# Head mix directly behind the next pair's scores, filling projections behind both

### What is the reference?

```python
def dilated_group(q, k, v, window, dil):
    ...
    s = jnp.einsum("bhrnqe,bhrnke->bhrnqk", qs, kb) * (e ** -0.5)
    ...
    s = jnp.where(valid, s, -jnp.inf)
    mx = jnp.max(s, axis=-1, keepdims=True)
    p = jnp.exp(s - mx)
    den = jnp.sum(p, axis=-1)
    o = jnp.einsum("bhrnqk,bhrnke->bhrnqe", p, vb) / den[..., None]
```

### What does the change do?

In the loop over the four pairs, `mix(pr - 1)` moves from behind the filling part to directly behind the scores of pair `pr`; the filling part now follows the mix and stands directly ahead of `turn_p(pr)`. For pair 0 of a group, which has no mix, the order is as before. The last part of a group (fill, mix of pair 3, fill) is also as before. No instruction is added or removed, and the other engines' programs are the same.

```diff
                 for pr in range(4):
                     scores(pr)
-                    fill()
                     if pr:
                         mix(pr - 1)
-                    elif opening:
+                    fill()
+                    if opening and pr == 0:
                         pe.wait_ge(sem("at_proj"), taken_up)
                     turn_p(pr)
```

### What did one profiled run look like?

One profiled execution on the slowest core, in us unless ns is written; L12 is line 12 of the kernel. 1 busy time (PEld: TensorE's weight loads), 2 busy tenths in 40 slices (PEclk: granted clock), 3 DMA queues, 4 the chain that ended last, 5 costly groups with the idle time before them and its releaser, 6 DMA issues.

```text
span 1644.3 us, 25079 instructions
## 1 busy us (share of the span) xinstructions
PE 1552.6 (94%) x10678; PEld 1034.0 (63%) x10678; DVE 476.5 (29%) x928; ACT 264.5 (16%) x667; POOL 78.1 (5%) x142
## 2 busy tenths in 40 slices
PE   9999999998989899999999998898999999999999
PEld 7855655555555576455556555554788778758874
DVE  4951000000000313440000000000445887245652
ACT  1020000000000112210000000001232343312331
POOL 0000000000000000000000000000000432101120
PEclk9999999999999999999999999999999999999999
DMA  9689999999999952499999999999343233333420
GB/s 387 270 326 373 422 428 428 428 426 430 428 427 426 424 201 102 152 422 409 427 429 426 430 427 428 428 427 426 155 154 128 91 141 110 146 108 149 154 103 26
DMA packets 38661, 502.50 MB, mean 306 GB/s; under 512 B 4288, under 2 KB 4544, under 8 KB 6208
## 3 DMA queue, kind: packets, MB, share of 16 engines
q1 hardware_dynamic: 38016, 499.42, 73.8%
q0 software_dynamic: 576, 2.10, 0.3%
HBM read 500.45 MB, written 1.05 MB: 305 GB/s over the span
## 4 chain that ended last, share of the span: by engine, by line
PE 77%; DMA 13%; DVE 6%; ACT 2%; issue 2%; SPq 0%; DVEq 0%; ACTq 0%
PE ps L903 12%; PE ps L926 10%; PE ps L1363 10%; DMA ring<-in_expert_up 9%; PE ps L766 8%; PE ps L989 7%; PE ps L798 6%; PE ps L882 4%; PE ps L948 4%; DMA ring<-in_expert_down 3%; DVE arena L2334 2%; PE ps L1320 2%; PE ps L1148 2%; PE ps L1169 2%; PE ps L831 1%
## 5 line engine op out<-in xcount | busy, mean ns | idle before, releaser
L903 PE MATMUL ps<-x_tok,tables_sb 128*128 128x256 f32 x1216 | 302.6, 392 | 0.0
L903 PEld LDWEIGHTS ps<-x_tok,tables_sb 128*128 128x128 f32 x1216 | 218.6, 189 | 102.5 <-issue 78.0
L926 PE MATMUL ps<-ring,arena 128*32 128x256 f32 x3968 | 238.6, 382 | 31.5 <-DMA ring<-in_expert_up 22.5
L926 PEld LDWEIGHTS ps<-ring,arena 128*32 128x32 f32 x3968 | 118.7, 109 | 140.3 <-issue 31.0
L766 PE MATMUL ps<-spare,ring 128*128 128x256 f32 x768 | 167.1, 380 | 1.1 <-DVE spare L2211 1.1
L2450 DVE TENSOR_TENSOR arena<-arena,ps 128x128 f32<-128x128 f32 x64 | 18.4, 288 | 498.3 <-ACT arena L1813 498.3
L766 PEld LDWEIGHTS ps<-spare,ring 128*128 128x128 f32 x768 | 145.5, 190 | 21.5 <-DVE spare L2211 1.3
L989 PE MATMUL ps<-ring,arena 128*32 128x512 f32 x928 | 113.5, 605 | 20.2 <-ACT arena L1808 11.3
L1363 PE MATMUL ps<-ring 128*128 128x256 f32 x480 | 110.5, 383 | 0.0
L1363 PEld LDWEIGHTS ps<-ring 128*128 128x128 f32 x480 | 89.5, 190 | 16.7 <-issue 4.6
L798 PE MATMUL ps<-ring,arena 128*128 128x512 f32 x224 | 98.6, 595 | 1.1 <-DVE arena L2386 0.6
(11 more groups left out here) (314 smaller groups left out, 1384.6 us busy)
## 6 DMA issues: line engine op xcount, KB each, us to landing
ring<-in_expert_up SPq DMA_DIRECT2D x124, 2048.0 KB, 20.7
ring<-in_stream SPq DMA_DIRECT2D x43, 2048.0 KB, 8.1
ring<-in_expert_down SPq DMA_DIRECT2D x42, 2048.0 KB, 24.5
ring<-in_expert_down SPq DMA_DIRECT2D x32, 1024.0 KB, 22.9
arena<-in_expert_up SPq DMA_DIRECT2D x4, 2048.0 KB, 11.6
arena<-in_expert_down SPq DMA_DIRECT2D x2, 2048.0 KB, 12.4
tables_sb<-in_expert_down SPq DMA_DIRECT2D x2, 2048.0 KB, 9.8
spare<-in_expert_down SPq DMA_DIRECT2D x2, 2048.0 KB, 10.2
```

Of the source, the lines that this page charges most:

```text
L903: pe.matmul(ps[:, b, 0:TOK], ident, x[:, 0, 0:TOK], start=True, stop=True, skip_group_check=True)
L926: ins = pe.matmul(ps[q * SLOTS:(q + 1) * SLOTS, 4 + e % 2, 0:TOK] .rearrange("p (g n) -> p g n", g=2), xg[:, 4 * half + k, e * SLOTS:(e + ...
```

### What were the times without the change?

| | |
|---|---|
| time, median of 3 | 1646.4 us |
| span of the profiled execution | 1644.3 us |
| TensorE matmuls busy | 1552.6 us (94%) |
| VectorE busy | 476.5 us (29%) |
| ScalarE busy | 264.5 us (16%) |
| DMA, share of 16 engines (main queue) | 73.8% |
| TensorE's share of the chain that ended last | 77% |

### What was expected?

The prediction took TensorE to bound the kernel where the change acts and up to the end. Its terms of added waiting summed to 6.2 us, giving a forecast of 1652.3 us, between 1648.5 and 1656.

### What happened to the run time?

About level: a run takes 0.36% more time than it did.

The changed kernel takes 1652.13 us, the median of six runs (1649.90 to 1656.62), against 1646.54 us for the kernel before in the same comparison (1646.02 to 1648.14). The ratio is 1.0036, with a 95% interval from 1.0024 to 1.0049. The change makes the kernel slower by 5.6 us.

What follows compares the result with a forecast made beforehand.

Steps and rivals of the forecast that it cites:

- Almost no idle time to remove: Last third of the kernel: transpositions wait on exponentials only 0.8 us together, both at first pairs, where the order is unchanged.
- The largest exposed waits: Group 0, mixes of pairs 0 and 2: copies end after the next scores, leaving TensorE idle 0.6 and 2.2 us.
- pair 1 of group 1: Mix of this pair: the copy ends at 1381.27, the scores at 1380.97, so 0.3 us of idle TensorE.
- the slip of VectorE's corner work with the filling: Group 1, round of pair 1's copy: VectorE's corner moves later with the filling, about another 0.7 us.
- 0.6 us for pairs 0 and 2 of group 1: Group 1, pairs 0 and 2: these may add 0.6 us.
- 0.8 us for group 3: Group 3, built like group 1: estimated to add 0.8 us.
- 0.4 us for groups 2 and 4: Groups 2 and 4, whose VectorE is nearly free: estimated to add 0.4 us together.
- The estimate of 0.6 us for the fourth transposition of group 0: Group 0: VectorE's corner addition in the masking chain waits for the later filling, 0.6 us more at this transposition.
- What it adds is an earlier deadline: At each moved mix, only the next scores, about 1 us, hide both copies; any later copy becomes idle TensorE.
- It also removes no instruction: Whole change: no instruction is removed, and the mix costs what it cost.
- The way to the other side: Copies and VectorE's work slide forward, only the first exposed wait counts: stays at 1647 us; chance 0.17 within 0.2%.

### Why was the prediction right, and which of its terms were off?

The forecast was 1652.3 us, in a range from 1648.5 to 1656, with 0.80 on slower by over 0.2%. Measured were 1652.13 us. The direction and the main mechanism, idle TensorE ahead of a mix whose copy is late, hold. That the time is met to 0.2 us is partly luck: a term of 1.64 us was missing, and it was offset by waits that were estimated 0.63 us too high in all and by a gain of 0.88 us that was not foreseen. Also, the terms add up to 6.2 us, which on 1646.4 us makes 1652.6 us; nothing accounts for the 0.3 us down to the forecast.

**The main cause.** The change puts each mix directly behind the next pair's scores. That shortens the time that the copies of the transposed probabilities have, from a filling of 4 to 7 us plus the scores to the scores alone, about 1 us. In group 0 ScalarE's copy of pair 2 is queued behind the root of the next group's query norms, and TensorE stood idle for 2.26 us ahead of the mix. Directly behind that, the granted clock was 0.50 for the 3 us from 1343.50 to 1346.50, and the time from the mix to the next transposition was 9.70 us, 1.64 us more than at full clock. Moving this one mix alone made the stretch of the attention groups 3.79 us longer, of 6.33 us for the whole change; the other fourteen alone made it 2.40 us longer. With the change kept and both engines' copies of pair 2 put ahead of the norm work, the wait was 0.24 us, the clock stayed at 1.00, the stretch was 3.39 us shorter than in the changed kernel, and the kernel took 1649.45 us, where the kernel before took 1647.20 us on the same chip.

**"Almost no idle time to remove" was right, with one row misread.** TensorE's waits on the exponentials ahead of a transposition were 0.8 us in the last third before and 0.8 us after. The prediction put both of them at first pairs, where the order does not change. The larger one stands at the third pair of group 4, whose scores start at 1598.53, and so in the changed part. The new order did not remove it; the wait is 0.48 us in both kernels:

```profile
1604.39 0.87 PE L1461 MATMUL ps<-tables_sb,spare 128*128 128x128 f32 x6 [0.48 <-ACT spare L1982]
```

```profile
1610.20 0.87 PE L1461 MATMUL ps<-tables_sb,spare 128*128 128x128 f32 x6 [0.48 <-ACT spare L1982]
```

The first line is the kernel before, the second the changed one.

**The largest exposed waits were sized well.** The rule was: idle time is the end of the later copy less the end of the scores, both read from the trace of before. It gave 0.6 and 2.2 us for pairs 0 and 2 of group 0, and 0.62 and 2.26 us were measured. For pair 1 of group 1 it gave only 0.3 us, and an estimate added 0.7 for the slip of VectorE's corner work with the filling; 1.10 us were measured. In the changed kernel VectorE's addition of a corner block (L2736) waits 1.15 us for the filling there, and all of VectorE's queue behind it moves along, the copy (L2808) included:

```profile
1380.48 0.42 DVE L2736 TENSOR_TENSOR tables_sb<-tables_sb,ps 128x256 f32<-128x256 f32 x1 [1.15 <-PE ps L1363]
...
1384.59 0.40 PE L1447 MATMUL ps<-arena 64*128 64x128 f32 x4
...
1385.61 0.42 DVE L2808 COPY arena<-ps 128x256 f32<-128x256 f32 x1
...
1386.09 0.66 PE L1478 MATMUL ps<-arena 128*64 128x128 f32 x8 [1.10 <-DVE arena L2808]
```

The estimates were somewhat high: 0.6 us for pairs 0 and 2 of group 1 (0.32 us measured, all of it at pair 0), 0.8 us for group 3 (0.63), 0.4 us for groups 2 and 4 (0.30, in group 2).

**The estimate of 0.6 us for the fourth transposition of group 0 was too high.** It was to wait because the corner addition inside the masking chain comes later. In the changed kernel no wait is marked there. The transposition starts 1352.88 - 1349.18 = 3.70 us behind the start of the second part of the filling, where in group 3, with the same instructions, it is 1575.25 - 1571.80 = 3.45 us: a delay of about 0.25 us. In a run with 14 useless matmuls in the idle time, and the clock at 1.00, it was 3.70 us as well. Only with the copies put first was a wait marked, of 0.32 us.

**"What it adds is an earlier deadline" left out the clock.** The sum counted idle time alone and took TensorE for equally fast behind it. That term was worth 1.64 us in the profiled execution: with useless matmuls in place of the idle time the clock stayed at 1.00, and the time from the mix to the next transposition fell from 9.70 to 8.06 us.

**"It also removes no instruction" left out a small gain.** With the mix behind the scores and the filling ahead of the transposition, a round without a wait can be shorter, for example 7.69 us in place of 7.85 us in group 3. There a transposition directly behind a filling started 3.46 us after the filling's last 16 records began, where a mix had started 3.55 us after them, and the next scores started 0.74 us and not 0.81 us after the transposition. Why these instructions follow each other faster in that order stays open. The net of such gains over all groups is worked out and not tried by itself: the waits at the mixes (2.26 + 0.62 + 0.32 + 1.10 + 0.30 + 0.63 = 5.23), one new wait of a filling in group 1 (0.34) and the clock (1.64) make 7.21 us, while the groups grew by 6.33 us, so 0.88 us were won. It is not spread evenly: in group 4 the rounds of pairs 1 and 2 were 0.15 and 0.00 us shorter, while the part of group 3 behind its last scores was 0.25 us longer with no wait marked.

**The way to the other side did not come.** It was that the copies slide forward, only the first exposed wait counts, and the time stays as it was. Each engine's queue kept its order and its own waits, so every late copy was paid for where it stood.

### What carries over to other kernels?

Before work is moved ahead of a filling part, compare the end of each input of that work with the end of what then stands ahead of it. Read from the old trace, the difference gave the new idle time to within 0.1 us in two places here. In a third, where the copying engine itself waited for the filling that moved back, it gave 0.3 us and 1.10 us came, so follow the producing engine's own waits too. Look also at what the other engines have queued ahead of the producing instruction: a copy behind a norm's root left TensorE idle for 2.26 us and cost 1.64 us more by the clock behind it, and putting the copies first gave 3.39 us of that back. Idle time of TensorE can cost more than its length, so a wait in an otherwise dense stretch is to be priced both with and without a low clock behind it.

### What was not expected of the hardware?

A single idle time of 2.26 us, in a stretch where TensorE otherwise hardly paused, was followed by a granted clock of 0.50 in both kernels that had it, the changed one and the one with that mix alone moved. Sixteen matmul records that otherwise took 3.72 us took 4.98 and 4.56 us there. In the kernels where the idle time was 0.24 us, or filled with 3.39 us of useless matmuls, or absent, the clock stayed at 1.00; so it did behind the wait of 1.10 us in group 1. Each of these is one trace.

The length of the idle time alone does not settle it, as stages ahead of the attention show, where the code is the same in all kernels. In the mixture of experts one and the same wait for a weight lasted 1.82 us in the trace of the kernel before and 1.80 us in that of the changed kernel. Behind it, at 535.29 and 534.50 us, the same 16 matmul records (output 128x512) took 1.92 us at a clock of 1.00 in the one and 3.62 us in the other, where the clock was 0.51.

In the kernel before, an idle time of 2.59 us ahead of 546.53 us was followed by 1.00. In the changed kernel the clock was also 0.50 from 1194 to 1196 us, behind 3.6 us of 32 narrow matmul records (output 128x16) and with no idle time marked there. So the 1.64 us are the price where the clock fell, and another execution with the same wait may not pay them; what decides it was not found. Such stretches ahead of the attention are one thing that makes the times scatter.

The fourteen useless matmuls, float32 of 128x128, appear as 28 records and took 3.39 us, or 0.24 us each, where the estimate ahead of the run was 2.1 / 14 = 0.15 us. Per record that is 0.12 us, the same as in a run of 16 transpositions of 128x128 (1.91 us, one record each). So they were not slow; each left two such records. The four matmuls of a mix in group 1 (8 records, weights of 128x64) took 0.66 us, or 0.17 us each.
